# Four-layer pooling and gMLP trunk on eight cores: weights stored as tiles, x and y stored with features first

**Profiler page.** The page is one execution under the profiler, slowest core; times in us unless marked ns, Lnnn a source line. Parts: engine busy times, 40 slices in busy tenths (PEclk is TensorE's granted clock), DMA queues, the critical chain, the costliest instruction groups (busy, mean ns, idle before and its releaser), DMA issues.

```text
span 2899.9 us, 46582 instructions; the slowest of 8 cores (2881.9 to 2899.9 us)
## 1 busy us (share of the span) xinstructions
PE 2627.3 (91%) x16975; PEld 1545.4 (53%) x16975; DVE 1167.5 (40%) x2413; ACT 774.4 (27%) x1435; POOL 212.0 (7%) x273
## 2 busy tenths in 40 slices
PE   3688999998669999999899899999867999999997
PEld 2555555554545555555555555555444555555554
DVE  0654242424546523223177424242454552322335
ACT  2545101012321630110146510101332162011024
POOL 1110101010000000010100010101000000000000
PEclk7899999998889999999999999999988999999998
DMA  9875444352012433443501543425201241233202
GB/s 177 124 94 89 66 59 72 46 82 43 2 23 44 59 59 59 66 76 49 83 6 24 81 66 59 74 44 86 39 1 23 32 57 30 30 45 44 37 1 118
DMA packets 188182, 164.43 MB, mean 57 GB/s; under 512 B 5235, under 2 KB 149035, under 8 KB 187930
## 3 DMA queue, kind: packets, MB, share of 16 engines
q0 software_dynamic: 165200, 137.77, 33.1%
q1 hardware_dynamic: 22762, 23.67, 2.9%
HBM read 290.34 MB, written 10.67 MB: 104 GB/s over the span
## 4 chain that ended last, share of the span: by engine, by line
PE 81%; DVE 6%; DMA 5%; ACT 4%; issue 3%; SPq 1%; POOL 0%; DVEq 0%; ACTq 0%; POOLq 0%
PE ps L1119 21%; PE ps L1125 21%; PE ps L1137 20%; PE ps L1109 7%; PE ps L1061 5%; DVE wk L1495 2%; DMA wsl<-w_ada 2%; DMA xT<-xp 2%; PE ps L1097 2%; PE ps L960 2%; DMA wsl<-ffn_w_down 1%; DVE small L1473 1%; ACT arena L1251 1%; PE ps L931 1%; DVE tmp L1361 1%
## 5 line engine op out<-in xcount | busy, mean ns | idle before, releaser
L1119 PE MATMUL ps<-hT,wsl 128*128 128x512 bf16 (+3 forms) x3520 | 702.8, 342 | 13.5 <-ACT hT L1215 12.9
L1137 PE MATMUL ps<-wk,wsl 128*128 128x512 bf16 (+3 forms) x3520 | 650.1, 343 | 48.7 <-DMA wsl<-ffn_w_down 30.6
L1125 PE MATMUL ps<-hT,wsl 128*128 128x512 bf16 (+3 forms) x3520 | 694.0, 341 | 0.0
L1539 DVE TENSOR_TENSOR wk<-ps,sq 128x512 bf16<-128x512 f32 (+3 forms) x440 | 258.7, 588 | 969.3 <-PE ps L1125 916.1
L1260 ACT ACTIVATE sq<-ps 128x512 bf16<-128x512 f32 (+3 forms) x440 | 226.1, 514 | 1420.9 <-PE ps L1119 1402.2
L1376 DVE SCALAR_TENSOR_TENSOR xT<-ps,mod,xT 128x512 f32<-128x512 f32 (+2 forms) x640 | 409.5, 641 | 301.5 <-PE ps L1137 229.8
L1137 PEld LDWEIGHTS ps<-wk,wsl 128*128 128x128 bf16 x3520 | 345.6, 99 | 328.3 <-issue 67.1
L1119 PEld LDWEIGHTS ps<-hT,wsl 128*128 128x128 bf16 x3520 | 345.3, 99 | 292.7 <-issue 27.9
L1125 PEld LDWEIGHTS ps<-hT,wsl 128*128 128x128 bf16 x3520 | 347.6, 99 | 275.0 <-issue 5.0
L1109 PE MATMUL ps<-wk,wsl 128*128 128x512 bf16 (+3 forms) x1280 | 251.7, 340 | 1.0 <-DVE wk L1434 1.0
L1188 ACT ACTIVATE sq<-xT 128x512 bf16<-128x512 f32 (+3 forms) x360 | 188.5, 537 | 204.1 <-PE ps L960 123.3
(11 more groups left out here) (100 smaller groups left out, 1055.3 us busy)
## 6 DMA issues: line engine op xcount, KB each, us to landing
wsl<-w_ada POOLq DMA_DIRECT2D x96, 512.0 KB, 11.4
wsl<-ffn_w_gate POOLq DMA_DIRECT2D x44, 512.0 KB, 7.4
wsl<-ffn_w_up POOLq DMA_DIRECT2D x44, 512.0 KB, 8.9
wsl<-ffn_w_down POOLq DMA_DIRECT2D x44, 512.0 KB, 9.1
xT<-xp SPq DMA_DIRECT2D x16, 512.0 KB, 13.6
wsl<-gmlp_w_in POOLq DMA_DIRECT2D x16, 512.0 KB, 9.4
yp<-arena SPq DMA_DIRECT2D x16, 512.0 KB, 2.7
wsl<-pool_w_out POOLq DMA_DIRECT2D x8, 512.0 KB, 10.9
```

The lines of the kernel that those rows point to most:

```text
L1119: ins = pe.matmul(ps[:, pg, 0:n], wcols(("gate", i, t))[:, k, fc * 128:(fc + 1) * 128], hT[:, k, span(b)], start=k == 0, stop=k == 7)
L1125: ins = pe.matmul(ps[:, pu, 0:n], wcols(("up", i, t))[:, k, fc * 128:(fc + 1) * 128], hT[:, k, span(b)], start=k == 0, stop=k == 7)
L1137: ins = pe.matmul(ps[:, p, 0:n], wrows(tile)[:, kk % 2, oc * 128:(oc + 1) * 128], wk[:, kk, span(b)], start=kk == 0, stop=kk == nk - 1)
L1539: dve.tensor_tensor(out=wk[:, wc, span(b)], in0=ps[:, banks.place.get(("up", i, t, fc, b), 0), 0:n], in1=sq[:, sq_ring.place.get(("silu", ...
```

**Starting point.**

| | before |
|---|---|
| median of 3 runs (lowest to highest) | 2898.26 us (2895.91 to 3009.03) |
| the profiled execution's own time | 2901.44 us |
| its span, slowest core | 2899.9 us |
| TensorE (PE) busy | 2627.3 us, 91% |
| DVE, ACT, GpSimd busy | 1167.5, 774.4, 212.0 us |
| mean granted TensorE clock, slowest core | 0.951 |
| DMA packets | 188182, 164.43 MB; 149035 of them under 2 KB |
| share of the chain that ended last | PE 81%, DVE 6%, DMA 5%, ACT 4%, issue 3% |

**Computes.**

```python
for i in range(4):
    sh1, sc1, g1, sh2, sc2, g2 = split(silu(c) @ w_ada[i] + b_ada[i])
    h = rmsnorm(x, norm_mix[i]) * (1 + sc1) + sh1
    if i % 2 == 0:   # means over the last 2, 4, 8, 16 rows, less the row itself
        out = ((pooled(h, history) @ w_grp) * scale) @ w_out      # w_grp: 4 groups of 256 x 256
    else:
        u, v = split(h @ w_in)                                    # 1024 x 2048
        v = layernorm(v)                                          # also an output for the samples
        out = (u * (tril(w_s) @ v + b_s)) @ w_out                 # in chunks of 128 tokens
    x = x + g1 * out
    h = rmsnorm(x, norm_ffn[i]) * (1 + sc2) + sh2
    x = x + g2 * ((silu(h @ w_gate[i]) * (h @ w_up[i])) @ w_down[i])
y = rmsnorm(x, norm_final)
```

**Modification.** Host code lays each weight out as the tiles that are loaded, `[tile, 128, 2048]`, so that a tile's load reads 8 KB a partition in one piece. x, c, the vectors and the outputs are stored with features first, so the transposes and the copies behind them go. x is loaded by block, y stored by block and pair of feature chunks, straight from `yT`.

With it the walk changes: the last three down tiles of a layer are asked for ahead of the next mixer's weights (in layer 0 the tiles of the conditioning stay first, one pipeline step shorter); in the gMLP the v product of a tile stands ahead of the statistics of the one before it; PSUM banks are taken by the least recent use, and are kept until the unit that reads them has been passed in the walk.

```diff
@@ class Ring
     def take(self, owner, freed, n=1, keep=False):
         if owner in self.place:
             return self.place[owner]
-        p = self.next
-        while (n == 2 and p % 2) or p + n > self.n or any(p + q in self.kept for q in range(n)):
-            p = (p + 1) % self.n
-        self.next = (p + n) % self.n
+        fit = [p for p in range(0, self.n - n + 1, n) if not any(p + q in self.kept for q in range(n))]
+        p = min(fit, key=lambda p: max(self.since[p + q] for q in range(n)))
...
+            self.since[p + q] = self.turn
...
     def drop(self, owner):
-        self.kept.discard(self.place[owner])
+        self.turn += 1
+        for q in range(self.size[owner]):
+            self.kept.discard(self.place[owner] + q)
+            self.since[self.place[owner] + q] = self.turn
@@ walk, v_rows
             for tt in cfg.parts(b) + [None] * (b == order[-1]):
                 tb = late.pop() if late else None
-                if tb is not None:
-                    p.v_stats(i, tb)
-                yield
-                if tb is not None:
-                    p.v_norm(i, tb)
-                yield
...
                     p.v_rows(i, tt)
                     late.append(tt)
...
+                if tb is not None:
+                    p.v_stats(i, tb)
+                yield
+                if tb is not None:
+                    p.v_norm(i, tb)
                 yield
@@ walk
-    before = each(tiles, 0.0, 0.24)(fetch)
+    before = later
...
         if i == 0:
-            pipeline(n1 + [pool(i), later] + n2, i, (4, 5, 6, 7))
+            pipeline(n1[1:] + [pool(i), later] + n2, i, (3, 4, 5, 6))
         else:                                     # both kinds of layer
+            for t in cfg.ffn_groups[-1]:
+                load(("down", i - 1, t))
@@ tensor_program
-        def xload(tt):
...
-        def final_turn(tt):
...
+        def v_norm(i, tt):
+            banks.drop(("v", i, tt))
...
@@ gpsimd_program, load
-            elif kind in ("down", "ada"):
-                src = ffn_w_down[i, t * 256:(t + 1) * 256, :] if kind == "down" else w_ada[
-                    i, (t % 4) * 256:(t % 4 + 1) * 256, (t // 4) * 1024:(t // 4 + 1) * 1024]
-                pool.dma_start(out=wrows(tile), in_=src.rearrange("(j p) n -> p j n", p=128)).then_inc(
-                    *sg.slot_in[s].up(tile, by=16))
...
-                pool.dma_start(out=wcols(tile), in_=src[:, c0:c0 + 256].rearrange(
-                    "(k p) n -> p k n", p=128)).then_inc(*sg.slot_in[s].up(tile, by=16))
+            layer = i // 2 if kind in ("grp", "v", "u") else i
+            pool.dma_start(out=wsl[:, s, :], in_=tiles_d[kind][layer, t]).then_inc(*sg.slot_in[s].up(tile, by=16))
@@ sync_program
         def start():
+            sync.dma_start(out=ccs, in_=cc[:, :, :]).then_inc(*sg.cc_in.up("cc", by=16))
+            x_block(0)
+            sync.dma_start(out=colv[:, :], in_=cols[:, :]).then_inc(*sg.cols_in.up("cols", by=16))
+            x_block(1)
             sync.dma_start(out=cstt[:, :], in_=cst[:, :]).then_inc(*sg.cst_in.up("cst", by=16))
...
+        def x_block(b):
+            sync.dma_start(out=xT[:, :, span(b)], in_=xt[:, :, span(b)]).then_inc(*sg.x_in[b].up(b, by=16))
...
+        def final_out(b, pair):
+            c = slice(2 * pair, 2 * pair + 2)
+            w.wait_ge(*sg.y_new.at(b, 2 * pair + 1))
+            sync.dma_start(out=yt[:, c, span(b)], in_=yT[b % 2][:, c, 0:blocks[b].n]).then_inc(
+                *sg.out_y[b % 2].up(b, pair, by=16))
```

More of the change, by code:

```diff
@@ L76, in __init__ @@
         self.n = n
-        self.next = 0
+        self.turn = 0
+        self.since = [0] * n
         self.place = {}
+        self.size = {}
         self.owner = [None] * n
@@ L86, in take @@
             return self.place[owner]
-        p = self.next
-        while (n == 2 and p % 2) or p + n > self.n or any(p + q in self.kept for q in range(n)):
-            p = (p + 1) % self.n
-            assert p != self.next, "no buffer is free"
-        self.next = (p + n) % self.n
+        fit = [p for p in range(0, self.n - n + 1, n) if not any(p + q in self.kept for q in range(n))]
+        assert fit, "no buffer is free for %s beside %s" % (owner, [self.owner[q] for q in self.kept])
+        p = min(fit, key=lambda p: max(self.since[p + q] for q in range(n)))
         self.place[owner] = p
+        self.size[owner] = n
         before = []
+        self.turn += 1
         for q in range(n):
@@ L378, in units @@
                 yield
-        return each(lambda b: 4 * tiles(b) + (b == order[-1]))(units)
+        return each(lambda b: 4 * len(cfg.tiles(b)) + 3 * (b == order[0]) + (b == order[-1]))(units)
     def v_rows(i):
@@ L389, in units @@
                 tb = late.pop() if late else None
+                if tt == "s":
+                    plan.v_sample(i)
+                elif tt is not None:
+                    plan.v(i, tt)
+                if tt is not None:
+                    p.v_rows(i, tt)
+                    late.append(tt)
+                else:
+                    for t in range(4):
+                        free(("v", i, t))
                 if tb is not None:
@@ L411, in units @@
                     p.v_mixed(i, tb)
+                if tb == 0:
+                    p.v_last(i)
                 yield
-                if tb == "s":
-                    p.v_last(i)
-        return each(lambda b: 5 * (tiles(b) + (b == order[-1])))(units)
+        return each(lambda b: 4 * (tiles(b) + (b == order[-1])))(units)
     def u(i):
@@ L490, in scaled @@
                 p.final_scale(b, c)
+                if c % 2:
+                    p.final_out(b, c // 2)
                 yield
[L493 to L500, removed]
+        return [(root(), 1, 0.0, 0.02), (scaled(), 8, 0.08, 1.0)]
     def later(b):
         return []
-    def at_once(units):
-        for unit in units:
-            pass
     plan.start()
@@ L639, in stats_before, with __init__ @@
         return (i if n >= 3 else i - 2, m - 1 if m else "s")
[L641 to L651, removed]
 class Signals:
-    def __init__(self, nc, stack, NTT):
+    def __init__(self, nc, stack, blocks):
         def new(name):
@@ L669, in __init__ @@
         self.slot_in = [new("slot_in%d" % s) for s in range(NSLOT)]
-        self.x_in = {tt: new("x_in_%s" % tt) for tt in ["s"] + list(range(NTT))}
+        self.x_in = [new("x_in%d" % b) for b in range(blocks)]
         self.hist_in = [new("hist_in%d" % q) for q in range(2)]
@@ L678, in __init__ @@
         self.out_v = new("out_v")
-        self.out_y = [new("out_y%d" % q) for q in range(3)]
+        self.out_y = [new("out_y%d" % q) for q in range(2)]
         self.cond_new = new("cond_new")
-        self.xa_new = new("xa_new")
         self.sq_new = new("sq_new")
@@ L826, in build_program @@
     R3 = arena[:, 3168:3680]
-    stage = [R0, R1, R2]
+    ccs = R2[:, 0:8 * (1 + NS)].rearrange("p (c n) -> p c n", c=8)
     yT = [hT.rearrange("p c n -> p (c n)")[:, q * 8192:(q + 1) * 8192].bitcast(F32).rearrange(
@@ L872, in x_written @@
             return [sg.x_new.at(kind, c, b)]
[L873 to L876, removed]
+        return [sg.x_in[b].at(b)]
     def x_of_norm(key):
@@ L902, in weights @@
             w.wait_ge(*sg.slot_in[plan.slot[tile]].at(tile))
[L904 to L919, removed]
         def ada_tile(i, t):
@@ L967, in norm_rstd @@
             banks.drop(("norm", key, b))
-        def row_out(owner, src, ready):
-            p = bank(owner, (sg.row_new, owner), (sg.row_new, owner))
-            w.wait_ge(*ready)
-            for c in range(8):
-                ins = pe.transpose(ps[0:16, p + c // 4, (c % 4) * 128:(c % 4 + 1) * 128], src[:, c, :], ident)
-            ins.then_inc(*sg.acc.up(*owner))
         def pool_hist(i):
             p = bank(("hist", i), (sg.pl_new, (i, 3)))
+            w.wait_ge(*sg.cst_in.last())
             for t in range(2):
@@ L1008, in pool_z @@
                 if g % 2 == 0:
-                    p = bank(("z", i, tt, g // 2), (sg.zv_new if g else sg.za_new, (i, tt)))
+                    p = bank(("z", i, tt, g // 2), (sg.zv_new if g else sg.za_new, (i, tt)), keep=True)
                 w.wait_ge(*sg.h_new.at(i, 0, 2 * g + 1, cfg.block_of(tt)))
@@ L1021, in pool_mix @@
             for quad in range(2):
-                p = bank(("mix", i, tt, quad), (sg.wk_new, ("mix", i, tt, quad)))
+                p = bank(("mix", i, tt, quad), (sg.wk_new, ("mix", i, tt, quad)), keep=True)
                 w.wait_ge(*(sg.zv_new if quad else sg.za_new).at(i, tt))
@@ L1055, in v_acc @@
         def v_acc(i, tt, npart):
-            p = bank(("v", i, tt), (sg.v_new, (i, tt)), (sg.v_new, (i, tt)))
+            p = bank(("v", i, tt), (sg.v_new, (i, tt)), (sg.v_new, (i, tt)), keep=True)
             for t in range(4):
@@ L1081, in v_mix @@
                 if g % 4 == 0:
-                    p = bank(("vmix", i, tt, g // 4), (sg.wk_new, ("vmix", i, tt, g + 3)))
```

(116 more changed lines are left out.)

267 lines of the change are left out of this document (63 added, 204 removed).

**After the run.** The edit saved 6.2% of the run time.

The changed kernel takes 2718.2 us where the kernel before takes 2898.3; the ratio is 0.938, with a 95% interval of 0.935 to 0.941, so 6.2% faster. The 2898.3 us is the median of three runs as it stands above; the ratio and all other times are of undisturbed executions, medians where there are several.

A forecast was written before the change was run, and what follows sets the result against it. TensorE, busy 91% of the span, was taken to bound the kernel wherever weights stream; gains where it idles or clocks lower, 43 + 22 + 8 + 13 = 86 us off 2898.3, gave 2812 us, 8 times in 10 between 2765 and 2858.

The forecast's parts named there:

- all four terms of the sum: Gains forecast at the start 43, layer ends 22, the gMLP 8 and the end 13 us: 86 us off 2898.3.
- The gMLP: TensorE waits 77.9 us for normalisation to free a PSUM pair; new order and banks may hide a little: 8 us.
- Layer ends: Last down weights asked for ahead of the next layer's mixer weights; of 30.6 us of waits, 22 us gained.
- The start: Waits for vectors (33.3 us) and x (24.0 us) lose their cause: 35 us, plus 8 us for work and pipeline step saved.
- the 35 us: At the start, the part of 57 us of waits for vectors and x counted as gained; conditioning weights must still land.
- The end: Output transposes, about 15 us shared with last down products, and the last transposes and copy go: 13 us gained.
- The weights' layout: At the start, weights come in longer pieces; part of the 35 us counted there, with no size of its own.
- The way to the slower side: Kept banks and whole-block x loads cost 0.3 us at 260 block changes; 2970 us; slower by over 2%: 0.04.

**Why the time fell by more than twice what was forecast.**

The forecast was 2812 us, between 2765 and 2858, faster. The direction was right; the time, 2718.2 us, lies 47 us below the range, and all four terms of the sum were wrong in size.

The main cause of the gain is the choice of PSUM banks, the buffers that TensorE writes its products into, and not the layout of the weights. In the kernel before, each v product of the gMLP took two of eight banks in turn, and in 11 of 16 tiles got the pair that the tile before still held; TensorE stood until ACT had normalised it (22 waits, 77.9 us). With that one choice forbidden and nothing else changed, the kernel took 2803.3 us for 2895.4: 92 us, half of the gain. With the old hand-out of banks put back into the changed kernel the time was 2904 us. That is more than the 92 us back: in the new order of the work the 22 waits came to 122.7 us. The other half of the gain lies at the layer ends (some 38 us), at the end of the program (30 us), in the further rules of the new hand-out, and 5 us at the start.

- **The gMLP, forecast 8 us.** This is the step that failed. The prediction saw the 77.9 us, named the pair that was waited for, and then took DVE and ACT for the limit because their work per tile stays. They were not: in the stretch from 760 to 820 us of the kernel before, DVE was busy 31 of 60 us and ACT 21. The chain showed it too: product, statistics, normalisation, next product, one after the other. When a chain closes into a loop in which no engine is busy throughout, a shortage of buffers or a bad choice of them is the thing to look for. The two stretches with a gMLP layer became 146 us shorter. By the runs, the one PSUM rule put into the kernel before is worth 95 us of that, the order of the down tiles 38 us and, in the changed kernel, keeping banks and taking the least recently used one 31 us. That is 18 us more than there is. So either the rest of the change, the new place of the v product in the walk among it, costs some 18 us in these stretches, or the parts do not simply add; no run tells which. The Trainium skill, Perfetto Trace Analysis, "Optimizing Tensor Performance", says that independent groups of matmuls should rotate through different PSUM banks, so that evacuating one overlaps the matmuls of the next. The traces agree: the v product waited 77.9 us for ACT while it came back to the same pair, and with the one rule that wait is gone.
- **Layer ends, forecast 22 us.** The mechanism was right, the size was off. With the down tiles asked for late again the changed kernel took 2760.1 us, 42 us more, for 29.0 us of waits. The forecast counted part of the wait, and not what comes with it: from 660 to 700 us the granted clock was 0.86 and 0.80 with these waits and 1.00 without.
- **The start, forecast 43 us.** It gave 5 us (first gate product at 203.1 us, before at 207.8). The waits for vectors and x went as foreseen, 57.3 us. In their place came 30.6 us for the pooling history, the wait for the conditioning's weights rose from 9.6 to 40.0 us, and that of the norm for the squares of x from 6.7 to 24.8. The DMA engines had been busy 0.94 and 1.02 of the first two stretches of 50 us, and were again, 0.95 and 0.88, at nearly the rate of before (167 and 186 GB/s, then 184 and 192). Nearly the same bytes had to land, 29.0 MB in the first 220 us before and 30.9 after. With the history asked for ahead of x the matmuls on it started 26 us sooner, and the kernel took 2711.7 us, 6.5 us less, while the waits for x and the conditioning grew. The failed term is the 35 us: the prediction had read the saturation and took them off all the same. After 100 us the share of the DMA engines is lower and TensorE still waits 16.5 us for conditioning weights; what bounds that part was not tested.
- **The end, forecast 13 us.** It gave 30 us. From the last gate product to the last down product 71.2 us became 50.7 (20.5 us), and from there to the end 25.8 us became 16.2. In every changed kernel this last part (from the last gate product on) takes 66 to 67 us, whatever else was put back; in the kernel before it takes 97 us, and with the bank rule alone also 97; so it comes with the new way of y, which was not tried by itself. The sum priced the transposes by their own 0.87 us for eight; it left out the waits for what they transpose (8.0 us on DVE) and the clock that fell to 0.83 and 0.60 in the last 40 us. These are the last stretches of the kernel before, then of the kernel after:

```profile
2840.00:2860.00 20.00, 16.57 (x113) 11.41 (x111) 10.06 (x17) 12.15 (x17) 0.00 (x0) 1.00 0.37 146
2860.00:2880.00 20.00, 13.54 (x79) 10.11 (x79) 9.66 (x18) 10.75 (x21) 0.00 (x0) 0.83 0.36 145
2880.00:2900.00 20.00, 12.25 (x45) 8.30 (x45) 7.94 (x16) 5.98 (x10) 0.00 (x0) 0.60 0.33 132
```

```profile
2660.00:2680.00 20.00, 19.33 (x93) 8.82 (x91) 12.81 (x19) 9.70 (x16) 0.00 (x0) 1.00 0.11 41
2680.00:2700.00 20.00, 18.48 (x122) 11.68 (x120) 18.47 (x33) 11.42 (x21) 0.00 (x0) 1.00 0.51 192
2700.00:2715.00 15.00, 2.63 (x8) 0.81 (x8) 9.76 (x21) 4.22 (x12) 0.00 (x0) 0.56 0.73 256
```

  TensorE is at full clock up to its last down product now. What the chain of the kernel after still holds is a store of y, out of a buffer that the last scalings on DVE (L1408) write again; DVE stands idle for it for 1.0 us:

```profile
2701.53 0.75 DVE hT L1408
2702.34 5.02 DMA yt<-hT
...
2708.73 1.98 DVE hT L1408 x5
```

- **The weights' layout.** The forecast took the longer pieces for a part of the gain at the start. With the weights back in their own shapes, and everything else changed, the kernel took 2715.9 us. The number of packets went from 180 to 53 thousand and the time did not move. The Trainium skill, Perfetto Trace Analysis, "DMA Optimizations", says that DMAs of less than 2 KB carry a large overhead per transfer, and ties the remedy to kernels bound by DMA. The share of busy DMA time agrees (35.4% with the short pieces, 30.7% with the long), and the DMA engines of this kernel were near full for the first 100 us of 2718 only.
- **The way to the slower side.** It had TensorE wait for banks that are kept longer, some 0.3 us at each of 260 block changes. Its arithmetic was off too: 260 times 0.3 us is 78 us and not 86, and without the start's 43 us as well the time would be 2933 us and not 2970. The opposite was seen: without keeping them and without taking the least recently used one, but with the one rule for the v product, the changed kernel took 2760.6 us, 42 us more. Nor did x by the block cost: in the first 300 us TensorE waited 30.7 us for x and its squares before (24.0 + 6.7), and 24.8 after.

**What to carry to other kernels.**

When an engine waits again and again for a buffer, look up which owner had that buffer before it; if it is the piece of work just ahead, while other buffers lie free, the hand-out is at fault, and the loop of product, evacuation, product can cost more than its waits (here 92 us for 77.9). A ring that mixes requests of one and two buffers from several interleaved stages does not rotate as its size suggests: choose by the time since the last reader. And where DMA engines are saturated, expect a wait that is removed to come back under another name unless bytes go; here 57 us of waits went from the start and 5 us were gained.

**What the runs showed of the hardware.**

The cost of waits spread over a stretch was larger than their sum: 92 us for the 77.9 us of the v product. With some 13 us between v products TensorE was granted a clock of 0.82 from 760 to 820 us, between its levels of 1.2 and 2.4 GHz as a mean of the stretch, where with the same work packed closer it had 1.00; 29.0 us of waits for down tiles cost 42 us. And casting loads that read 1 to 4 KB in a piece took 35.4% of the DMA engines' time in the changed kernel against 30.7% for 8 KB pieces, while the rate in the saturated first 50 us was 178 and 184 GB/s, nearly the same.
